# A two-layer trunk on eight cores: first projections taken from x times scale, the shift added as columns later

## The chip, the cores and the metric

One program runs on all 8 NeuronCores of one Trainium2 chip; cores 0 to 3 are one die, 4 to 7 the other. The cores don't talk to each other. Each does 768 tokens ("own x": three blocks of 256) through both layers; four of them start from a latent sequence's other half as well (512 tokens, "foreign x"), of which only the retention state is wanted; the other four do the same work on zeros. The metric is device microseconds of the slowest core.

## The reference, cut to what matters

```
sh1, sc1, g1, sh2, sc2, g2 = split(silu(cond) @ w_mod + b_mod, 6)
hmod = rms_norm(x, norm1) * (1 + sc1) + sh1
q, k, v, g, u, z = split(hmod @ w_in)                 # layer 0
o, s_fin = bidir_retention(q, k * dk**-0.5, v, log_gamma, s0)
ret = silu(g) * rms(o);  gm = gelu(u) * spatial_gate(norm(gelu(z)))
x = x + g1 * (concat(ret, gm) @ w_out)
x = x + g2 * (relu(modulated(x) @ w1)**2 @ w2)
# layer 1: short gated convolution in place of retention, then the same MLP
```

Here d_model is 1024, retention has four heads (q and k 128 wide, v 256), and u and z are 512 wide. The scale is folded with the norm's weight into one factor A = norm1 * (1 + sc1), so that hmod = x * rstd * A + sh1.

## The kernel before

Activations lie with channels on partitions, in eight tiles k of 128 channels by 768 tokens (512 with one condition, 256 with the other). Weights come in pieces of 128 x 4096 as bf16, converted on the way by loads that POOL issues in the order of `weight_stream` (L85). They land in a ring of eight 8 KB slots; a piece takes the slot that `free_order` names, once its last reader is done, and at most three pieces are under way (`load` in `pool_program`, L337).

Each engine has one program, written out by hand in order, with semaphores: `sp_program` (L307, loads of x and tables, stores), `pe_program` (L366), `act_program` (L930) and `dve_program` (L1264). An engine does its list strictly in order.

The front goes so. ScalarE squares x, TensorE sums the squares, ScalarE makes rstd. VectorE multiplies x by rstd into xr (L1332). TensorE multiplies the conditions by the modulation pieces, in halves: scale (0,1) and shift (0,0), first half, then second (`modulation`, L434 are warming matmuls between). VectorE adds the bias (L1276) and makes A (L1313); ScalarE and VectorE write hT = xr * A + shift, 512 and 256 columns each (L978, L1341). In between, four mask tables are made: exponentials on ScalarE into dec (L987), products and sums on VectorE (L1355, L1358).

q's product takes tile after tile of hT as they come (L453, L457): four tiles with the first half, four with the second. Then k's four units of 128 channels, u's four (`standing`), each unit 16 matmuls. k is copied to kf, turned by TensorE (`turned`, L475) and scaled into ksc by ScalarE and VectorE (L1377). The foreign x (xo, loaded by SP behind the last shift piece, L319) is squared, summed, normalized (L1386) and modulated into hoN beside u's units; then for four tiles of 128 tokens each TensorE makes foreign k and v (`other_kv`, eight matmuls of 512 columns a product) and sums the states (L542). z's six products follow, with their statistics on VectorE, six powers on POOL (L361) and the gate bias gb (L1442); then v, scores and outputs, g, and the rest of the two layers, which no line of the change touches.

Of the kernel before, what the change touches and what calls it, by code (L numbers as in the profile page):

```python
# [10 lines left out]
D = 1024  # L11
# [3 lines left out]
NSLOT = 8  # L15
INFLIGHT = 3
# [68 lines left out]
def weight_stream():  # L85

    s = [("mod", 0, 1, 0), ("mod", 0, 0, 0), ("in0", 0, IN0["q"]), ("mod", 0, 1, 1), ("mod", 0, 0, 1)]
    s += [("in0", 0, IN0[p]) for p in ("k", "u", "v0", "v1", "z", "g0")]
# [23 lines left out]
    free = [s[0], s[1], s[3], s[4]] + [("in0", 0, IN0[p]) for p in ("q", "u", "k")] + ["lent"]  # L112
    free += [("in0", 0, IN0[p]) for p in ("z", "v0", "v1")]
# [7 lines left out]
def _build(nc, counts):  # L121
# [39 lines left out]
    xT = sb("xT", [128, 8, NT])  # L161
    hT = sb("hT", [128, 8, HW], BF16)
    ring = [sb(f"ring{i}", [128, 4096], BF16) for i in range(NSLOT)]
    ident = sb("ident", [128, 128])
# [24 lines left out]
    pos["at"] = at_tq  # L189
    kso = sb("kso", [128, 2, 512], BF16)  # L190
    vo = sb("vo", [128, 2, 1024], BF16)
# [17 lines left out]
    qdT = sb("qdT", [128, 2, 4, 512], BF16)  # L209
    ksc = sb("ksc", [128, 6, 2, 512], BF16)  # L210
# [6 lines left out]
    pos["at"] = at_u + 6144  # L217
    kf = sb("kf", [128, 2, NT])

    pos["at"] = at_qk  # L220
# [8 lines left out]
    xo = sb("xo", [128, 2, 8, 256])  # L229
    triT = sb("triT", [128, 384])  # L230
    tp = sb("tp", [128, 2, 384])
    ip = sb("ip", [128, 2, 384])
    dec = sb("dec", [128, 2, 384])
    qrow = sb("qrow", [128, 2, 256])
    pos["at"] = zone + 16384
    sqo = sb("sqo", [128, 8, 256], BF16)
# [8 lines left out]
    Sin_now = sb("Sin_now", [128, 8, 256], BF16)  # L245
    pos["at"] = at_S
# [36 lines left out]
    where = {"lent": NSLOT - 1}  # L283
    fill = {}
    for i, key in enumerate(stream):
        s = i if i < NSLOT - 1 else where[free_order[i - NSLOT + 1]]
        where[key] = s
        fill[key] = sum(1 for k in stream[:i] if where[k] == s) + 1
# [18 lines left out]
    def sp_program(sp):  # L307
# [29 lines left out]
    def pool_program(pool):  # L337
        def load(i):
            if i == 0:
                for k in (0, 2, 4):  # L340
                    pool.wait_ge(*ld[f"x{k}"].at(0))
            if i >= INFLIGHT:
                pool.wait_ge(*piece_ready(stream[i - INFLIGHT]))
            if i >= NSLOT - 1:
                old = free_order[i - NSLOT + 1]
                pool.wait_ge(*(ve if old[0] == "mod" and old[1:3] in MOD_ROWS else mm).at("piece", old))
            kind, l, *rest = stream[i]
# [14 lines left out]
        for i in range(15, NP):  # L362
# [3 lines left out]
    def pe_program(pe):  # L366
# [48 lines left out]
        def standing(p, key, m, b):  # L415

            w = piece(("in0", 0, IN0[p]))
            for gi in (1, 0):
                a, b_, c = GRPS[gi]
                claim(b + gi)  # L420
                group(PS[b + gi][:, 0:b_ - a], [(w[:, k, m % 4 * 128:(m % 4 + 1) * 128], hT[:, k, a:b_]) for k in range(8)]
# [15 lines left out]
        for half in range(2):  # L437
            keep_warm((5, 7)[half], (6, 10)[half])
            modulation(0, 1, half, 6)
            keep_warm((5, 7)[half], (4, 16)[half])  # L440
            modulation(0, 0, half, 7)
            keep_warm((5, 6)[half], (20, 5)[half])
# [5 lines left out]
            for k in range(4 * half, 4 * half + 4):  # L448
                pe.wait_ge(*ac.at("h", 0, k))
                pe.wait_ge(*ve.at("h", 0, k))  # L450
                for m in range(4):
                    wt = w[:, k, m * 128:(m + 1) * 128]
                    inst = pe.matmul(PS[4 + m // 2][:, m % 2 * 256:m % 2 * 256 + 256], wt, hT[:, k, 512:768], start=(k == 0 and m % 2 == 0),  # L453
# [3 lines left out]
                    inst = pe.matmul(PS[m][:, :], wt, hT[:, k, 0:512], start=(k == 0), stop=(k == 7))  # L457
                    if k == 7:
                        inst.then_inc(*mm.up("q", m, 0))
        mm.mark("piece", ("in0", 0, IN0["q"]))  # L460
        for m in range(4):
            readers[m] = [ac.at("qT", m)]
            readers[4 + m // 2] = [ac.at("qTB", m)]


        def turned(m):
# [4 lines left out]
            pe.wait_ge(*ac.at("kf", m))  # L471
            for jt in range(2):
                for blk in range(3):
                    t = 2 * blk + jt
                    inst = pe.transpose(PS[6 + jt][:, blk * 128:(blk + 1) * 128], kf[:, m % 2, t * 128:(t + 1) * 128], ident[:, :])  # L475
# [4 lines left out]
        def other_stats(b, bk):  # L480
            claim(bk)
            pe.wait_ge(*ac.at("sqo", b))
            group(PS[bk][:, 0:256], [(ones_bf[:, :], sqo[:, k, :]) for k in range(8)]).then_inc(*mm.up("osum", b))
            readers[bk] = [ac.at("oln", b)]

        def k_unit(m):
            b = kbank[m]
            standing("k", ("k", m), m, b)
            for i in range(2):
                readers[b + i] = [ac.at("kf", m)]  # L490
# [8 lines left out]
        k_unit(0)  # L499
        k_unit(1)  # L500
        k_unit(2)
        turned(0)
        k_unit(3)
        turned(1)
        pe.wait_ge(*piece_ready(("in0", 0, IN0["u"])))
        u_unit(0)
        turned(2)
        u_unit(1)
        other_stats(0, 3)
        turned(3)  # L510
        u_unit(2)
        other_stats(1, 1)
        u_unit(3)
# [3 lines left out]
        def other_kv(t):  # L517
            lhs = lambda k: hoN[:, t // 2 % 2, k, t % 2 * 128:(t % 2 + 1) * 128]
# [4 lines left out]
            moving("k", ("ko", t), lhs, b)  # L523
            readers[b] = [ve.at("kso", t)]
            if t > 0:
                other_states(t - 1)
            for hv in range(2):
                if t == 0:
                    pe.wait_ge(*piece_ready(("in0", 0, IN0[f"v{hv}"])))
                b = obank[("vo", t, hv)]  # L530
                moving(f"v{hv}", ("vo", t, hv), lhs, b)
                readers[b] = [ac.at("vo", t, hv)]

        def other_states(t):
            if t == 0:
                for b in range(4, 8):
                    claim(b)
            r = t % 2
            pe.wait_ge(*ve.at("kso", t))
            pe.wait_ge(*ac.at("vo", t, 1))  # L540
            for h in range(4):
                inst = pe.matmul(PS[4 + h][:, 0:256], kso[:, r, h * 128:(h + 1) * 128], vo[:, r, h * 256:(h + 1) * 256],  # L542
                                 start=(t == 0), stop=(t == 3), skip_group_check=True)
                if t == 3:
                    inst.then_inc(*mm.up("So", 3, h))
            if t < 3:
                inst.then_inc(*mm.up("So", t))
            for h in range(4):
                readers[4 + h] = [ve.at("Sin", h)]

        for t in range(4):
            other_kv(t)
        mm.mark("piece", ("in0", 0, IN0["k"]))
        mm.mark("piece", "lent")
# [90 lines left out]
        pe.wait_ge(*piece_ready(("in0", 0, IN0["z"])))  # L645
        z_group(0)
        other_states(3)
        for t in range(1, 6):
            z_group(t)
            if t >= 4:  # L650
# [279 lines left out]
    def act_program(act):  # L930
# [42 lines left out]
        def h_out(half):  # L973
            act.wait_ge(*ve.at("Amod", 0, 0, half))
            act.wait_ge(*ve.at("mod", 0, 0, half))
            for k in range(4 * half, 4 * half + 4):
                act.wait_ge(*ve.at("xr", k))
                act.activation(hT[:, k, 0:512], xr[:, k, 0:512], AF.Identity, scale=Amod[:, 0, k, 0:1],  # L978
                               bias=mod[0][:, k, 0:1]).then_inc(*ac.up("h", 0, k))

        h_out(0)
        act.wait_ge(*ve.at("tri"))
        for h in range(4):
            if h > 0:
                act.wait_ge(*ve.at("mask", h - 1))
            for d in range(2):
                act.activation(dec[:, d, :], tp[:, d, :], AF.Exp, scale=lgB[:, 4 * d + h:4 * d + h + 1]).then_inc(*ac.up("decay", h, d))  # L987
        h_out(1)
# [6 lines left out]
        for m0 in (0, 2):  # L995
            act.wait_ge(*mm.at("q", m0 + 1, 1))
            for m in (m0, m0 + 1):
                act.activation(qk[:, m, 0, 512:768], PS[4 + m // 2][:, m % 2 * 256:m % 2 * 256 + 256], AF.Copy).then_inc(*ac.up("qTB", m))

        def q_out(m):  # L1000
            act.wait_ge(*ve.at("qdT", m))
            act.activation(qk[:, m, 0, 0:512], PS[m][:, :], AF.Copy).then_inc(*ac.up("qT", m))

        def k_out(m):
            b = kbank[m]
            act.wait_ge(*mm.at("k", m, 1))
            if m >= 2:
                act.wait_ge(*mm.at("kt", m - 2))
                act.wait_ge(*ve.at("kT", m - 2))
            act.activation(kf[:, m % 2, 512:768], PS[b + 1][:, 0:256], AF.Copy).then_inc(*ac.up("kf", m))  # L1010
            act.wait_ge(*mm.at("k", m, 0))
            act.activation(kf[:, m % 2, 0:512], PS[b][:, :], AF.Copy).then_inc(*ac.up("kf", m))

        def k_turned(m):
            act.wait_ge(*mm.at("kt", m))
            for d in range(2):
# [4 lines left out]
        def other_square(b):  # L1021
            act.wait_ge(*ld[f"xo{b}"].at(0))
            if b > 0:
# [831 lines left out]
```

## Time and profile before

| what | value |
|---|---|
| three runs | 665.11, 737.27, 744.64 us; median 737.27 |
| profiled execution | 661.8 us; its slowest core (5) has a span of 660.8 |
| spans of the cores | 657.3 to 660.8 us, granted clock 0.987 to 0.994 |
| busy on core 5 | TensorE 624.8, VectorE 369.4, ScalarE 313.3, POOL 45.2 us |
| moved by DMA | 93.04 MB, 141 GB/s over the span |

Times in rows are microseconds from the span's start, unless they are marked ns. A timeline merges like instructions in a row; "x4" is their count, the second column the time from the first's start to the last's end. What stands in brackets is the engine's idle time before and what ended it. A POOL row `ring<-...` is the issue of a piece; where it waited for DMA, the piece three places earlier had just landed. Matmuls are pipelined, so a row of them overlaps the next by a little.

### The profile page before, as it was taken

To read this page: it belongs to the slowest core of one execution; us is meant where nothing else is said; L and a number is where in the kernel's file an instruction comes from. 1 tells how busy PE (TensorE), PEld (TensorE's weight loads), DVE (VectorE), ACT (ScalarE), POOL (GpSimd) and SP (SyncE) were. 2 spreads that over 40 slices of the span, in tenths; PEclk is the share of its full clock that TensorE was granted. 3 is DMA by queue.
4 is the path that set the end of the run, shared out by engine and by line. 5 is a ranking of instruction groups with operands and counts; after the bars stand their busy time and mean duration, and the time that the engine had idled before them with its cause. 6 is when DMAs were issued, how large, how long until landed. Compare 5 with 4: busy or idle time off the path is not lost.

```text
span 660.8 us, 12270 instructions; the slowest of 8 cores (657.3 to 660.8 us)
## 1 busy us (share of the span) xinstructions
PE 624.8 (95%) x4207; PEld 373.5 (57%) x4207; DVE 369.4 (56%) x782; ACT 313.3 (47%) x563; POOL 45.2 (7%) x87
## 2 busy tenths in 40 slices
PE   0699999999999999999999999999999999999994
PEld 0255654566656656656566656666565565444584
DVE  0265543854744476667996115988857666312134
ACT  0746754566515497776121114333668777411011
POOL 1000001200101000000000000000000000000000
PEclk9989999999899999999999999999999999999998
DMA  8999998825999997593999999899955487530013
GB/s 225 163 170 209 228 181 141 150 96 115 192 167 169 174 171 132 93 164 72 162 176 171 174 173 169 143 165 180 160 113 112 81 134 138 104 73 1 0 63 130
DMA packets 18877, 93.04 MB, mean 141 GB/s; under 512 B 2432, under 2 KB 6912, under 8 KB 9216
## 3 DMA queue, kind: packets, MB, share of 16 engines
q0 software_dynamic: 11088, 78.78, 70.3%
q1 hardware_dynamic: 7728, 13.47, 6.3%
q8 instruction: 35, 0.57, 0.4%
q14 instruction: 26, 0.21, 0.1%
HBM read 164.73 MB, written 6.29 MB: 259 GB/s over the span
## 4 chain that ended last, share of the span: by engine, by line
PE 88%; DMA 4%; DVE 3%; issue 2%; ACT 1%; DVEq 0%; SPq 0%; POOL 0%; ACTq 0%; POOLq 0%
PE ps L725 53%; PE ps L377 17%; PE ps L907 13%; DMA ring<-l_w_mod 3%; PE ps L434 2%; DMA xT<-xin 2%; PE ps L457 1%; PE ps L453 1%; DVE bst L1426 1%; DVE xT L1669 0%; PE ps L395 0%; PE ps L575 0%; PE ps L475 0%; ACT sqo L1025 0%; PE ps L542 0%
## 5 line engine op out<-in xcount | busy, mean ns | idle before, releaser
L725 PE MATMUL ps<-hT,ring 128*128 128x512 bf16 (+1 forms) x1408 | 231.7, 326 | 0.5 <-DVE wbias L1600 0.3
L725 PEld LDWEIGHTS ps<-hT,ring 128*128 128x128 bf16 x1408 | 137.4, 98 | 90.6 <-issue 1.0
L1602 DVE TENSOR_TENSOR tq<-ps,rstd 128x256 f32<-128x256 f32 (+1 forms) x160 | 87.0, 555 | 60.5 <-ACT aT L1204 37.5
L1201 ACT ACTIVATE rl<-tq,wbias 128x256 f32<-128x256 f32 (+1 forms) x128 | 76.6, 608 | 27.0 <-DVE tq L1602 25.8
L725 PE MATMUL ps<-aT,ring 128*128 128x512 bf16 (+1 forms) x512 | 84.2, 326 | 0.0
L907 PE MATMUL ps<-aT,ring 128*128 128x512 bf16 (+1 forms) x512 | 83.9, 326 | 0.0
L1296 DVE SCALAR_TENSOR_TENSOR prod<-ring,scB 128x1024 bf16<-128x1024 bf16 x64 | 76.0, 1217 | 0.0
L1189 ACT ACTIVATE hT<-xT,Amod 128x256 bf16<-128x256 f32 (+1 forms) x48 | 26.9, 607 | 89.7 <-DVE xT L1566 89.7
L907 PEld LDWEIGHTS ps<-aT,ring 128*128 128x128 bf16 x512 | 50.1, 98 | 33.5
L725 PEld LDWEIGHTS ps<-aT,ring 128*128 128x128 bf16 x512 | 49.9, 98 | 32.3
L1566 DVE SCALAR_TENSOR_TENSOR xT<-ps,mod,xT 128x256 f32<-128x256 f32 (+1 forms) x48 | 28.6, 614 | 53.7 <-PE ps L725 52.2
L1204 ACT ACTIVATE aT<-rl 128x768 bf16<-128x768 f32 x64 | 54.1, 845 | 5.9
L377 PE MATMUL ps<-hT,ring 128*128 128x256 bf16 (+1 forms) x256 | 45.3, 334 | 0.3 <-DVE mod L1276 0.2
L1678 DVE SCALAR_TENSOR_TENSOR xT<-ps,mod,xT 128x512 f32<-128x512 f32 (+1 forms) x16 | 9.9, 618 | 62.3 <-PE ps L907 60.2
L377 PEld LDWEIGHTS ps<-hT,ring 128*128 128x128 bf16 x256 | 25.4, 100 | 15.9 <-issue 1.8
L377 PE MATMUL ps<-ring,hT 128*128 128x512 bf16 x144 | 33.5, 379 | 0.0
L350 POOL DMA_DIRECT2D ring<-l_ffn_w x32 | 16.9, 528 | 229.3 <-PE ps L725 127.3
L1254 ACT ACTIVATE tq<-xT 128x512 f32<-128x512 f32 (+1 forms) x12 | 6.3, 523 | 51.2 <-DVE xT L1678 41.6
L394 PE MATMUL ps<-nsq,ones_bf 128*128 128x256 bf16 x22 | 6.8, 309 | 19.6 <-DVE ip L1270 18.5
L725 PE MATMUL ps<-mixT,ring 128*128 128x256 bf16 (+1 forms) x128 | 23.4, 326 | 0.0
L943 ACT ACTIVATE nsq<-xT 128x768 bf16<-128x768 f32 x20 | 16.3, 833 | 13.6 <-DVE xT L1566 12.7
L377 PEld LDWEIGHTS ps<-ring,hT 128*128 128x128 bf16 x144 | 14.0, 98 | 14.0
(150 smaller groups left out, 641.5 us busy)
## 6 DMA issues: line engine op xcount, KB each, us to landing
ring<-l_ffn_w POOLq DMA_DIRECT2D x32, 1024.0 KB, 14.2
ring<-l_w_mod POOLq DMA_DIRECT2D x24, 1024.0 KB, 16.8
ring<-l_w_in POOLq DMA_DIRECT2D x14, 1024.0 KB, 18.3
xT<-xin SPq DMA_DIRECT2D x4, 768.0 KB, 11.1
ns<-Sfp SPq DMA_DIRECT2D x12, 256.0 KB, 2.9
ring<-l_w_out POOLq DMA_DIRECT2D x4, 768.0 KB, 11.8
xo<-xoth SPq DMA_DIRECT2D x2, 1024.0 KB, 19.0
ring<-l_w_out POOLq DMA_DIRECT2D x2, 1024.0 KB, 14.4
```

The costliest lines, as they stand in the source:

```text
L350: pool.dma_start(out=ring[where[stream[i]]][:, 0:n], in_=src).then_inc(*slot[where[stream[i]]].up(i, by=16))
L377: inst = pe.matmul(out, l, r, start=(i == 0), stop=(i == n - 1))
L434: pe.matmul(PS[b][:, :], ones_bf[:, :], ones_bf[:, :].unsqueeze(1).broadcast_to([128, 4, 128]), start=True, stop=True)
L725: inst = pe.matmul(PS[b][:, 0:width], w[:, k, m * 128:(m + 1) * 128], rhs(k), start=(first and k == ks[0]), stop=(last and k == ks[-1]))
L907: inst = pe.matmul(PS[b][:, 0:b_ - a], w[:, k, :], aT[:, k, a:b_], start=(k == 0), stop=(k == 31))
L943: act.activation(nsq[:, k % 2, :], xT[:, k, :], AF.Square).then_inc(*ac.up("nsq", n, k))
L1189: act.activation(hT[:, mg, a:b_], xT[:, mg, a:b_], AF.Copy, scale=Amod[:, l * 2 + ni, mg, c:c + 1]).then_inc(*ac.up("h", n, mg, gi))
L1201: act.activation(rl[:, m % 2, a:b_], tq[m % 3][:, a:b_], AF.Relu, bias=wbias[2 * l][:, m, c:c + 1]).then_inc(*ac.up("relu", l, m, gi))
L1204: act.activation(aT[:, m, :], rl[:, m % 2, :], AF.Square).then_inc(*ac.up("a", l, m))
L1296: dve.scalar_tensor_tensor(prod[:, c, :], w[:, j, :], 1.0, scB[:, c, :], OP.mult, OP.mult, accum_out=macc[:, r, j, c:c + 1]).then_inc(*ve. ...
L1566: dve.scalar_tensor_tensor(xT[:, mg, a:b_], PS[pbank[key + (mg,)] + gi][:, 0:b_ - a], mod[l][:, which * 8 + mg, c:c + 1], xT[:, mg, a:b_], ...
L1602: dve.tensor_tensor(out[:, a:b_], PS[b][:, 0:b_ - a], rstd[:, a:b_], OP.mult).then_inc(*ve.up(*sig, gi))
```

## The change

q, k and u are linear in hmod, so they are now computed from hx = xr * A, without the shift, and the shift goes through the same weights as two columns (one per condition): `bias_columns` multiplies the pieces of k, q and u by the shift, which VectorE copies behind hT's 768 columns. q, k and u stay as f32 copies (q0, k0, uT) until the bias is there; then ScalarE adds it (`q_final`, `k_final`, as gelu's bias for u), and VectorE adds it in making qdT. hT itself, for z, v and g, is made later from a second product x * rstd (`x_again` into xn).

With it the stream is put in another order (scale half 0, q, scale half 1, k, u, the two shift halves, v, z, g0), the foreign x is loaded by POOL behind the first five pieces, five ring slots serve the first pieces (k0 and the foreign h take the other three for the time being), two mask tables come before q's second half and two after, foreign k is done for all four tiles first, then the halves of v, and the transposes of k are spread over these and z.

```diff
-    s = [("mod", 0, 1, 0), ("mod", 0, 0, 0), ("in0", 0, IN0["q"]), ("mod", 0, 1, 1), ("mod", 0, 0, 1)]
-    s += [("in0", 0, IN0[p]) for p in ("k", "u", "v0", "v1", "z", "g0")]
+    s = [("mod", 0, 1, 0), ("in0", 0, IN0["q"]), ("mod", 0, 1, 1)] + [("in0", 0, IN0[p]) for p in ("k", "u")]
+    s += [("mod", 0, 0, 0), ("mod", 0, 0, 1)] + [("in0", 0, IN0[p]) for p in ("v0", "v1", "z", "g0")]
...
+    free = [s[0], s[2], s[5], s[6]] + [("in0", 0, IN0[p]) for p in ("q", "u")] + ["lent5", "lent6"]
+    free += [("in0", 0, IN0["k"]), "lent7"] + [("in0", 0, IN0[p]) for p in ("z", "v0", "v1")]
...
-        sp.wait_ge(*piece_ready(("mod", 0, 0, 1)))
-        for b in range(2):
-            sp.dma_start(out=xo[:, b, :, :], in_=xoth[b]).then_inc(*ld[f"xo{b}"].up(0, by=16))
-        sp.wait_ge(*ve.at("mask", 3))
-        sp.wait_ge(*ac.at("qdec"))
+        sp.wait_ge(*piece_ready(("in0", 0, IN0["v1"])))
+        sp.wait_ge(*mm.at("u", 3, 0))
         sp.dma_start(out=SinF[:, :, :], in_=s0[:, :, :]).then_inc(*ld["s0"].up(0, by=16))
+        sp.wait_ge(*mm.at("So", 1, 3))
         sp.dma_start(out=gbB[:, :, :], in_=gb_d[:, :, :]).then_inc(*ld["gb"].up(0, by=16))
...
-        for i in range(15):
+        for i in range(5):
             load(i)
-            if i == 11:
+        for b in range(2):
+            pool.dma_start(out=xo[:, b, :, :], in_=xoth[b]).then_inc(*ld[f"xo{b}"].up(0, by=16))
+        for i in range(5, 11):
+            load(i)
...
-        for i in range(15, NP):
+        for i in range(11, NP):
             load(i)
```

In TensorE's program, from k on:

```diff
+        for m in range(4):
+            k_unit(m)
         pe.wait_ge(*piece_ready(("in0", 0, IN0["u"])))
+        for m in range(4):
+            u_unit(m)
+        modulation(0, 0, 0, 4)
+        other_stats(0, 6)
+        other_stats(1, 7)
+        keep_warm(3, 14)
+        modulation(0, 0, 1, 5)
+        pe.wait_ge(*ve.at("sh", 0))
+        bias_columns("k", 6)
+        bias_columns("q", 7)
+        bias_columns("u", 4)
...
         for t in range(4):
+            other_k(t)
...
+        for hv in range(2):
+            for t in range(4):
+                other_v(hv, t)
+                if t > 0:
+                    other_states(hv, t - 1)
+                elif hv > 0:
+                    other_states(0, 3)
+                if (hv, t) in ((0, 3), (1, 1), (1, 3)):
+                    turned(hv + t // 2 - (hv == 0))
...
         z_group(0)
-        other_states(3)
+        other_states(1, 3)
         for t in range(1, 6):
             z_group(t)
+            if t == 2:
+                turned(3)
```

In ScalarE's:

```diff
+        hx_out(0)
+        decay(0)
+        decay(1)
+        hx_out(1)
+        decay(2)
+        for m in range(4):
+            q_out(m)
+        decay(3)
+        k_out(0)
...
+        u_out(0)
+        u_out(1)
+        other_square()
+        u_out(2)
+        u_out(3)
+        other_rms(0)
+        other_rms(1)
+        other_h(0, (0, 1, 2, 3))
+        h_out(0)
+        other_h(0, (4, 5))
+        other_h(1, (4, 5))
+        k_final(0)
+        h_out(1)
```

In VectorE's:

```diff
+        decay_mask(0)
+        decay_mask(1)
+        hx_out(1)
+        q_out(0)
+        q_out(1)
+        decay_mask(2)
+        k_out(0)
+        decay_mask(3)
...
+        u_out(2)
+        other_square()
+        u_out(3)
+        other_norm(0)
+        other_norm(1)
+        dve.wait_ge(*ac.at("qdec"))
+        dve.tensor_scalar(qdec[:, :, :, :], qdec[:, :, :, :], colsT[:, 8:9], None, OP.mult).then_inc(*ve.up("qmask"))
+        modulation(0, 0, 0, 4)
+        other_h(1, (0, 1, 2, 3))
+        h_out(0)
+        for k in range(4, 8):
+            x_again(k)
+        modulation(0, 0, 1, 5)
+        dve.wait_ge(*ve.at("mod", 0, 0, 1))
+        dve.tensor_copy(hT[:, :, 768:770], mod[0][:, 0:8, :]).then_inc(*ve.up("sh", 0))
+        other_h(0, (6, 7))
+        other_h(1, (6, 7))
+        bias_out("k", 4, 6)
...
```

## Rows read from the trace of the kernel before

**Rows 1.** The page's part 4, shares of the chain of waits by engine, whole span.
```profile
PE 88%; DMA 4%; DVE 3%; issue 2%; ACT 1%; DVEq 0%; SPq 0%; POOL 0%; ACTq 0%; POOLq 0%
```

**Rows 2.** The chain in order of time, core 5: start us, us, what.
```profile
54.84 0.27 PE ps L453
...
60.20 7.80 PE ps L377 x48
...
68.00 0.65 PE ps L475 x6
...
93.11 0.44 PE ps L542 x4
```

**Rows 3.** Timeline of TensorE, core 5: start us, us, instructions, count [idle before <-releaser].
```profile
86.05 7.07 PE L377 MATMUL ps<-ring,ring 128*128 128x512 bf16 x32
...
108.08 1.89 PE L377 MATMUL ps<-ring,hT 128*128 128x512 bf16 x8
...
125.75 0.38 PE L640 MATMUL ps<-wsT,zn 128*128 128x128 bf16 x4 [0.21 <-ACT v_tok L1106]
...
166.12 0.94 PE L377 MATMUL ps<-scT,ring 128*128 128x2 bf16 x32
```

**Rows 4.** Timeline of POOL, core 5: issues of weight pieces and the waits before them.
```profile
33.11 0.53 POOL L350 DMA_DIRECT2D ring<-l_w_mod  x1 [6.19 <-DMA ring<-l_w_mod]
...
39.60 0.53 POOL L350 DMA_DIRECT2D ring<-l_w_in  x1 [5.96 <-DMA ring<-l_w_in]
...
51.48 0.53 POOL L350 DMA_DIRECT2D ring<-l_w_in  x1 [5.76 <-DMA ring<-l_w_mod]
```

**Rows 5.** Timeline of VectorE in the first 60 us, core 5.
```profile
29.42 3.56 DVE L1332 TENSOR_TENSOR xr<-xT,rstd 128x768 f32<-128x768 f32 x4 [10.77 <-ACT lgB L961]
...
34.43 1.38 DVE L1341 TENSOR_SCALAR hT<-xr,Amod,mod 128x256 bf16<-128x256 f32 x4 [0.25 <-DVE mod L1276]
...
39.36 0.96 DVE L1355 TENSOR_TENSOR dec<-dec,ip 128x768 f32<-128x768 f32 x1
...
42.50 0.96 DVE L1355 TENSOR_TENSOR dec<-dec,ip 128x768 f32<-128x768 f32 x1 [1.32 <-ACT dec L987]
...
50.86 0.24 DVE L1313 SCALAR_TENSOR_TENSOR Amod<-mod,vecBT 128x4 f32<-128x4 f32 x2
```

**Rows 6.** Timeline of VectorE from 52 to 128, core 5.
```profile
68.77 1.14 DVE L1377 TENSOR_SCALAR ksc<-ps,kd 128x384 bf16<-128x384 f32 x2 [1.19 <-PE ps L475]
...
80.81 2.35 DVE L1386 TENSOR_TENSOR xo<-xo,rstd 128x1024 f32<-128x1024 f32 x2
...
119.57 0.70 DVE L1442 TENSOR_TENSOR ps<-ps,gbB 128x512 f32<-128x512 f32 x1
...
122.16 1.23 DVE L1475 CAST Sin_now<-SinF 128x2048 bf16<-128x2048 f32 x1
```

**Rows 7.** Timeline of ScalarE from 52 to 128, core 5.
```profile
53.77 2.94 ACT L978 ACTIVATE hT<-xr,mod,Amod 128x512 bf16<-128x512 f32 x4 [5.08 <-DVE mod L1276]
...
82.80 2.08 ACT L1039 ACTIVATE ring<-xo,mod,Amod 128x256 bf16<-128x256 f32 x4
...
84.78 0.37 ACT L1032 ACTIVATE rstd<-ps 128x256 f32<-128x256 f32 x1
...
85.24 0.42 ACT L1034 ACTIVATE rstd<-rstd 128x256 f32<-128x256 f32 x1
```

**Rows 8.** Busy time by microsecond, core 5: PE, PEld, DVE, ACT, POOL, granted clock, DMA, GB/s.
```profile
31.00:32.00 1.00, 0.00 (x0) 0.00 (x0) 1.00 (x2) 0.49 (x3) 0.00 (x0) 1.00 0.98 164
...
33.00:34.00 1.00, 1.00 (x33) 0.82 (x31) 0.40 (x5) 0.00 (x0) 0.53 (x1) 0.50 1.21 172
...
38.00:39.00 1.00, 1.00 (x4) 0.39 (x3) 1.00 (x2) 0.29 (x1) 0.00 (x0) 0.50 1.01 180
```

**Rows 9.** DMA issues: what, engine, count, KB each, us to landing.
```profile
ns<-Sfp SPq DMA_DIRECT2D x12, 256.0 KB, 2.9
...
gbB<-gb SPq DMA_DIRECT2D x1, 256.0 KB, 30.8
```

More of the change, by code:

```diff
@@ L488, in k_unit @@
             standing("k", ("k", m), m, b)
-            for i in range(2):
-                readers[b + i] = [ac.at("kf", m)]
+            readers[b] = [ac.at("k0", m)]
+            readers[b + 1] = [ve.at("k0", m)]
         def u_unit(m):
@@ L522, in other_kv @@
             b = obank[("ko", t)]
-            moving("k", ("ko", t), lhs, b)
+            moving("k", ("ko", t), other_lhs(t), b)
             readers[b] = [ve.at("kso", t)]
[L525 to L532, printed above, removed]
@@ new lines, in other_states @@
+        def other_states(hv, t):
+            b = 4 + hv
+            if t == 0:
+                claim(b)
+            pe.wait_ge(*ve.at("kso", t))
+            pe.wait_ge(*ac.at("vo", hv, t))
+            for i in range(2):
+                h = 2 * hv + i
+                inst = pe.matmul(PS[b][:, i * 256:(i + 1) * 256], kso[:, t, h * 128:(h + 1) * 128], vo[:, t % 2, i * 256:(i + 1) * 256],
+                                 start=(t == 0 and i == 0), stop=(t == 3), skip_group_check=True)
+            inst.then_inc(*mm.up("So", hv, t))
+            readers[b] = [ve.at("Sin", 2 * hv + 1)]
@@ L557, in v_group @@
+        mm.mark("piece", "lent7")
         def v_group(i):
@@ L1004, in k_out @@
[L1004 to L1012, printed above, removed]
+            k_out(1 + d)
+        k_out(3)
@@ new lines, in other_h, with h_out @@
+        def other_h(b, ks):
+            act.wait_ge(*ve.at("mod", 0, 0, ks[0] // 4))
+            act.wait_ge(*ve.at("xon", b, ks[0] // 4))
+            for k in ks:
+                act.activation(hoN[:, b, k, :], xo[:, b, k, :], AF.Identity, scale=Amod[:, 0, k, 0:1],
+                               bias=mod[0][:, k, 0:1]).then_inc(*ac.up("ho", b))
+        def h_out(half):
+            act.wait_ge(*ve.at("mod", 0, 0, half))
+            for k in range(4 * half, 4 * half + 4):
+                act.wait_ge(*ve.at("xn", k))
+                if k == 0:
+                    act.wait_ge(*ve.at("mask", 3))
+                act.activation(hT[:, k, 0:512], xn[:, k % 4, 0:512], AF.Identity, scale=Amod[:, 0, k, 0:1],
+                               bias=mod[0][:, k, 0:1]).then_inc(*ac.up("h", 0, k))
@@ new lines, in u_out, with k_final @@
+        def u_out(m):
+            act.wait_ge(*mm.at("u", m, 0))
+            act.activation(uT[:, m, 0:512], PS[ubank[m]][:, :], AF.Copy).then_inc(*ac.up("u", m))
+        def k_final(m):
+            if m == 0:
+                act.wait_ge(*ve.at("bias", "k"))
+            act.wait_ge(*ve.at("k0", m))
+            act.wait_ge(*ac.at("k0", m))
+            for a, b_, c in GRPS:
+                act.activation(k0[:, m, a:b_], k0[:, m, a:b_], AF.Identity, bias=wbias[0][:, 4 + m, c:c + 1]).then_inc(*ac.up("kb", m))
@@ L1054, in act_program @@
+        u_out(0)
[11 more added lines that the diff above has]
+        h_out(1)
+        k_final(1)
+        for m in range(4):
+            q_final(m)
+            vo_out(0, m)
+            if m == 1:
+                k_final(2)
+            if m == 3:
+                k_final(3)
         k_turned(0)
-        k_out(3)
+        vo_out(1, 0)
@@ L1332, in x_rms, with hx_out @@
                 dve.tensor_tensor(xr[:, k, :], xT[:, k, :], rstd[:, :], OP.mult).then_inc(*ve.up("xr", k))
-        def h_out(half):
-            for i, which in enumerate((1, 0)):
-                modulation(0, which, half, 6 + i)
-            dve.wait_ge(*ve.at("mod", 0, 0, half))
+        def hx_out(half):
+            modulation(0, 1, half, 6)
             dve.wait_ge(*ve.at("Amod", 0, 0, half))
@@ L1340, in h_out, with x_again @@
             for k in range(4 * half, 4 * half + 4):
-                dve.tensor_scalar(hT[:, k, 512:768], xr[:, k, 512:768], Amod[:, 0, k, 1:2], mod[0][:, k, 1:2], OP.mult, OP.add
+                dve.tensor_scalar(hx[:, k, 512:768], xr[:, k, 512:768], Amod[:, 0, k, 1:2], None, OP.mult).then_inc(*ve.up("hx", k))
+        def x_again(k):
+            if k >= 4:
+                dve.wait_ge(*ac.at("h", 0, k - 4))
+                dve.wait_ge(*ve.at("h", 0, k - 4))
+            dve.tensor_tensor(xn[:, k % 4, :], xT[:, k, :], rstd[:, :], OP.mult).then_inc(*ve.up("xn", k))
+        def h_out(half):
+            dve.wait_ge(*ve.at("mod", 0, 0, half))
+            dve.wait_ge(*ve.at("xn", 4 * half + 3))
+            dve.wait_ge(*ve.at("mask", 3))
+            for k in range(4 * half, 4 * half + 4):
+                dve.tensor_scalar(hT[:, k, 512:768], xn[:, k % 4, 512:768], Amod[:, 0, k, 1:2], mod[0][:, k, 1:2], OP.mult, OP.add
                                   ).then_inc(*ve.up("h", 0, k))
@@ L1352, in dve_program, with decay_mask @@
         dve.wait_ge(*ve.at("ind"))
-        for h in range(4):
+        def decay_mask(h):
             dve.wait_ge(*ac.at("decay", h, 1))
@@ L1408, in dve_program @@
+        q_final(0)
+        other_k(2)
+        q_final(1)
+        other_k(3)
+        q_final(2)
+        q_final(3)
+        k_final(0)
+        k_final(1)
         k_turned(0)
-        k_out(2)
+        k_final(2)
         k_turned(1)
-        k_out(3)
-        u_out(0)
+        k_final(3)
         k_turned(2)
-        u_out(1)
-        k_turned(3)
-        u_out(2)
-        other_norm(0)
-        u_out(3)
-        other_norm(1)
-        for t in range(4):
-            other_k(t)
         def z_stats(t):
```

336 lines of the change are left out of this document (179 added, 157 removed).

## The prediction

> **What bounds the kernel now.** I read the shares of the chain of waits first: TensorE holds 88% of it [rows 1], so time falls only where TensorE works less or waits less. Next comes the chain in order of time at the front: the second half of q's product starts at 54.84, k's units follow at 60.20 [rows 2], the products of the foreign x at 86.05, the first z product at 108.08 [rows 3]. From 54.84 on TensorE hardly pauses. Ahead of that it waits for modulation pieces: POOL's wake-ups show that the second piece of the stream has landed at 33.11, the third at 39.60, the fifth at 51.48 [rows 4], 6.1 apart. Then come the timelines of VectorE and ScalarE, which price what the change moves [rows 5 to 7]. The reader should see there that much of the foreign x's work now runs beside k's and u's products. All sums are for core 5, the slowest.
>
> The sum is made against the profiled execution's 661.8 us (span 660.8, 1.0 around it). That is 3.3 under the lowest run shown, 665.11, and 75.5 under the median, 737.27; the forecast is for executions like the profiled one.
>
> **The front.** In the new order q is the second piece, landed at 33.11 rather than 39.60, and the scale's second half the third, at 39.60 rather than a place later; u is the fifth, at 51.48 [rows 4]. What q's second half now waits for is no landing, though, but VectorE, which has two mask tables ahead of it. It ends the first xr at 32.98 (29.42 + 3.56), has the first scale at about 33.5, does four hx (1.38: 34.9), four xr (3.56: 38.5), two small scalings (38.7), the first table, and starts the second 3.14 later (42.50 - 39.36, of which it waits 1.32 for ScalarE's exponentials): 41.85, with 1.8 of work to 43.65. Modulation and scale take 0.6 to the end of the scale's row; ScalarE's first hx 0.73 (2.94 over 4) [rows 5, 7]. So the second half starts at about 45.1 and takes the 5.36 from 54.84 to 60.20 [rows 2]: 50.45, **9.7 earlier**.
>
> Then k and u: eight units at 2.60 (three in 7.80), 20.8, to 71.25. Before, 25.9 lay between 60.20 and 86.05, since four groups of transposes (0.65 each), two foreign statistics (0.88 each, as four such matmuls take 0.44) and a short wait lay there [rows 2, 3]. So u is done **14.8 earlier**. The evictions stay ahead: per unit of 2.60 they take ScalarE and VectorE less than 1 each.
>
> **What comes behind u.** Here the change gives it back. TensorE does the shift's first half (0.8), two statistics (1.75), 14 warming matmuls (0.216 each, 3.0) and the shift's second half (0.8): done at 77.6. Then it must wait for the shift columns in hT. They stand at the end of a list of VectorE's that can't start before the first statistic is done, at 71.25 + 0.8 + 0.88 = 72.95:
> - logarithm and exponential on ScalarE 0.88 (84.78 to 85.66), with hand-overs: 73.95 [rows 7];
> - two normalizations of the foreign x, 2.35 each: 78.65 [rows 6];
> - qdec times the mask, 2048 columns f32, which the trace doesn't have: 1.23 as the copy of 2048 columns, or 2.35 as two products of 1024 with two inputs. I take 1.2, as it has one input tensor like the copy: 79.85 [rows 6];
> - the shift's sum 0.3, four foreign h and four own h, 1.38 each four: 82.9 [rows 5];
> - four more xr, into a buffer that ScalarE empties. ScalarE starts at 80.2 with four foreign h (2.08) and has its first own h (0.73) at 83.0, so VectorE runs from 83.1 to 86.65 [rows 5, 7];
> - the second shift and its copy into hT, 0.4: 87.1.
>
> The Trainium skill, page "VectorE: DVE Perf Modes", section "The perf-mode tier table", gives 1227 ns for a scaling of 2048 f32 columns in SBUF; by it the sum stays as it is, while by the slower bound it would be 1.1 longer.
>
> So TensorE stands still for about **9.5**. Three groups of bias columns, 32 two-column matmuls each, cost what a modulation's 32 do, 0.8 [rows 3]: 89.6. Then come 12 products, 7 pairs of state matmuls and three groups of transposes. Of the 22.03 from 86.05 to 108.08, 3 x 0.44 were states, 20.7 products; with 7 x 0.22 and 3 x 0.65 that is 24.2 [rows 2, 3]. z starts at **113.8, 5.7 later**. ScalarE's new work beside it (k and q with bias, eight tiles of about 0.9, four own h, and eight evictions of 0.6) is some 15 of these 24 and stays beside it.
>
> **z.** The fourth transposes (0.65, less two state matmuls, 0.22) stand in it, and VectorE gets 1.14 more [rows 6] in a row of statistics that already ends last: TensorE waits at 125.75 [rows 3]. About **+1.0**; bounds 0.4 and 2.
>
> **The clock.** On core 5, TensorE was idle from 31 to 32 with the granted clock at 1.00, and from 33 to 39 it worked at 0.50 [rows 8], the level of 1.2 GHz. A pause of 9.5, followed by two-column matmuls, should do that again; six microseconds at that level would cost three, three would cost one and a half. I take **+2.1**, bounds 0 and 3. The Trainium skill, page "TensorE: Matmul & The Clock Gate", section "HAM oscillation — how this bites in real kernels", says that the matmuls behind a long pause start at the lower clock; by it the sum keeps the 2.1, without it the time would be 668.5. The trace's fall to 0.50 agrees with it.
>
> **Edits at nothing.** The foreign x in the weight queue: its two loads stand behind u and ahead of the first shift piece. Each reads half the source bytes of a piece, so that piece lands some 6 later, at about 64; it is wanted at 71.25, and k's and u's products hide it; without them it would cost up to 6. Ring slots 5 to 7 go to k0 and the foreign h, so v's first piece waits for the first shift's use (72) and lands near 80, a piece's time later; it is wanted at 96.5, and the products of the foreign k hide it. Pieces behind g0 now stand on POOL behind z's six powers, at about 129; the first gate modulation used its piece at 166.12 [rows 3] and will come later still, a cover of some 40. SP holds s0 until v1 has landed, near 88, and z wants it at 118; the state stores stand behind gb there, but the states come later. The two mask tables that move behind q's second half, gelu's bias and the copies that change engines lie beside TensorE's work, which is 20.8 of units there.
>
> **Sum:** 5.7 + 1.0 + 2.1 = +8.8: 670.6, 1.3% slower. From z on, ring slots come free as TensorE gets on, so the shift is carried to the end.
>
> **Rivals.**
> - *TensorE goes straight through.* If the list behind u is no bound, TensorE has the shift at 77.6, ends the bias columns at 80 and starts z at 104.2: 3.9 earlier, with z's 1.0, 659. For it: VectorE works faster than its rows where waits are in them. Against it: the links add up to 14 us from their rows, on one engine in its written order. It takes a list under 5. 8%.
> - *gb comes late* (much slower). SP now issues gb when the last foreign state is done, 2 behind z's start, at 116. Before, VectorE first added it at 119.57, 11.5 behind z's start [rows 6], so it has some 9.4. It landed after 30.8, a store of the same size after 2.9 [rows 9]. At 30.8, z's row and TensorE behind it wait 21 more: 692; it decides from 9.4 on. Against it: before, it stood behind s0 and several weight pieces, and at 116 few should be under way. 7%.
> - *The front doesn't move* (slower too; the reorder doesn't do what it says). If the tables hold q's second half where it was, as ScalarE and VectorE alternate in them, the 9.7 is gone: 680. For it: each table waits for the one before [rows 5]. Against it: only two of four stand there now, and they start no later than before. 7%.
>
> **How the numbers follow.** The likeliest case, 78%, gives **670.6**, its own range 665 to 676 by the bounds of the clock (-2.1, +0.9), of z (-0.6, +1), of qdec (+1.1) and some 2 for hand-overs in a list of a dozen links. To hold 8 in 10 the range is 661 to 680: it takes in the third rival, reaches most of the way to the first and leaves out the second. 2% is 13.2, about what a measurement of this kernel can tell from no change: 648.6 and 675.0. Faster by more would need 10 beyond what the first rival gives: 0.03. Slower: the second and third rival, 0.14, and 0.04 from the upper end of the likeliest case: 0.18. Within: 0.79.
>
> **What would show it.** q's second half near 45 and u done near 71; then a pause of TensorE of 8 to 11, released by VectorE's copy of the shift, with 0.50 behind it in the granted clock; z near 114 to 116. If TensorE waits there for a ring piece instead, or gets the columns before 80, I am wrong in the list behind u; if u is done after 75, in the front; if VectorE waits for gb, the second rival is right.

## The result, and the profile after

The changed kernel takes 696.15 us (median of four, 695.88 to 697.27); the kernel before, beside it, took 664.94 and 665.11. The ratio is **1.0468 [1.0445, 1.0491]**: 4.7% slower, where 670.6 (1.3%) was forecast and the range ended at 680. Executions of either kernel in which a pair of cores or more has a much lower mean clock are left out of every comparison; the one profiled here is in, though all its cores except 2 and 3 show a granted clock of 0.81 for 4 to 15 us between 56 and 74 and again between 100 and 121, and e0 below, the same kernel without that, gives 691.2 and 691.6.

The shares of the chain of waits, whole span, of the kernel after; they answer to [rows 1]:

```profile
PE 79%; DVE 6%; DMA 6%; issue 4%; ACT 3%; SPq 0%; DVEq 0%; ACTq 0%
PE ps L759 50%; PE ps L394 14%; PE ps L941 12%; DMA ns<-Sfp 4%; DMA vecBT<-vecB 2%; DVE xr L1404 1%; PE ps L412 1%; DVE xo L1498 1%; DVE bst L1573 1%; PE ps L472 0%; PE ps L411 0%; ACT nsq L977 0%; DVE xT L1817 0%; SPq L322 0%; DVE gtmp L1666 0%
```

TensorE has lost nine points of the chain, and a transfer that was nowhere in it holds 4%: ns<-Sfp, the stores of the retention states. The list of TensorE's waits (its longest, for the first sums of squares, stood in the kernel before too and is left out) says how that transfer reaches TensorE (us in total, times, longest; slowest core 1):

```profile
...
PE ps L394 <- DVE hT L1547: 9.7, 1, 9.7
PE ps L603 <- DVE PT L1634: 9.3, 1, 9.3
PE ps L394 <- ACT rstd L1204: 5.8, 3, 4.8
...
```

The first of these is the pause that was forecast. The other two lie behind z, and the engines that they name had waited themselves: ScalarE for a free buffer, "ACT Sfp L1186 <- DMA ns<-Sfp: 20.8, 2, 11.5", and VectorE for ScalarE.

To see where the time goes, I cut the span at four points of TensorE's work: the first product of foreign k, the first z product, the fifth gating product (L640 before, L668 after) and the first g product. Columns: stretch, its length, busy time of PE, PEld, DVE, ACT and POOL, granted clock, DMA share, GB/s. Before, core 5, then after, core 3, which had no 0.81 in its front:

```profile
86.05:108.08 22.03, 22.03 (x110) 10.58 (x109) 6.13 (x10) 10.46 (x16) 1.01 (x2) 1.00 1.02 175
108.08:125.75 17.67, 17.46 (x97) 8.63 (x96) 12.56 (x34) 9.93 (x16) 5.77 (x9) 1.00 0.74 125
125.75:155.98 30.23, 30.12 (x209) 20.02 (x210) 20.66 (x35) 18.80 (x38) 0.58 (x2) 1.00 0.42 113
```

```profile
89.21:115.65 26.44, 26.44 (x134) 13.21 (x132) 13.49 (x25) 19.71 (x36) 1.58 (x3) 0.92 0.69 125
115.65:134.54 18.89, 17.91 (x102) 9.15 (x100) 14.70 (x38) 12.53 (x23) 5.78 (x9) 1.00 0.10 20
134.54:184.90 50.36, 34.43 (x209) 20.88 (x209) 20.62 (x35) 18.42 (x38) 1.64 (x4) 0.83 0.79 150
```

Foreign k begins 3.2 later, its stretch is 4.4 longer, z's 1.2: 8.8 so far, the size that was forecast. The third stretch is **20.1 longer**, with the same 209 matmuls: they are busy 4.3 longer, as the granted clock falls to 0.83 in the mean, and 15.8 is waiting. The last column but one points at the reason. Before, the DMA engines are busy for 0.74 of z's stretch and 0.42 of the next. After, they rest during z (0.10) and are busy for 0.79 of the next. The timeline of POOL, core 1, shows what they do there, and that of ScalarE what it costs:

```profile
137.13 1.44 POOL L378 TENSOR_TENSOR bst<-bst,mhalf 128x1 f32<-128x1 f32 x1 [2.30 <-DVE bst L1577]
138.52 1.11 POOL L363 DMA_DIRECT2D ring<-l_w_mod  x2
139.61 0.55 POOL L363 DMA_DIRECT2D ring<-l_w_in  x1
149.91 0.53 POOL L363 DMA_DIRECT2D ring<-l_w_mod  x1 [9.75 <-PE ps L603]
157.01 0.53 POOL L363 DMA_DIRECT2D ring<-l_w_mod  x1 [6.57 <-DMA ring<-l_w_mod]
```

```profile
143.88 0.60 ACT L1186 ACTIVATE Sfp<-ps 128x512 f32<-128x512 f32 x1
...
163.55 0.60 ACT L1186 ACTIVATE Sfp<-ps 128x512 f32<-128x512 f32 x1 [11.50 <-DMA ns<-Sfp]
...
176.16 0.60 ACT L1186 ACTIVATE Sfp<-ps 128x512 f32<-128x512 f32 x1 [9.31 <-DMA ns<-Sfp]
```

The five pieces that now stand behind z's sixth power (numbers 11 to 15 of the stream, counted from 0) leave POOL from 138.52 on; before, the same five left it at 85.48, 92.81, 108.78, 109.33 and 123.75. SP issues the twelve state stores from 144.55 on, so they run beside these pieces. There are three Sfp buffers; the fourth state waits until the first store has landed. These are the times to landing of the twelve stores, least, median and most, before (core 5) and after (core 1):

```profile
DMA to landing us min/median/max: 2.1/2.9/21.7
```

```profile
DMA to landing us min/median/max: 2.2/11.6/28.8
```

The median of after mixes two kinds: five stores issued when no piece is under way (176.8 to 189.5) land after 2.2 to 3.1, the seven beside pieces after 11.6 to 28.8.

The 21.7 of before is the lesson that was missed. Taken one by one, the first nine stores of before, issued from 129.8 to 154.3, land after 4.8 at most; only the first two of them ran beside a piece, number 15, which lands at 133.5. The last three, issued from 156.5 on, behind two weight pieces that leave POOL at 155.38 and 155.93, take 12.7 to 21.7. No state comes behind them, so nobody waits. The trace of before thus showed the price, in a place where it cost nothing.

### The profile page after: what moved, and what is told of

The parts are those of the page before. It is cut to its first block, busy times and chain, and to the rows that moved or that the text cites. A ratio compares the mean times of both kernels' runs of the same rounds, so it can differ in the third digit from the quotient of the medians.

```text
span 694.8 us, 12557 instructions; the slowest of 8 cores (687.8 to 694.8 us)
## 1 busy us (share of the span) xinstructions
PE 633.2 (91%) x4289; PEld 377.0 (54%) x4289; DVE 384.8 (55%) x810; ACT 323.0 (46%) x582; POOL 46.3 (7%) x89
## 4 chain that ended last, share of the span: by engine, by line
PE 79%; DVE 6%; DMA 6%; issue 4%; ACT 3%; SPq 0%; DVEq 0%; ACTq 0%
PE ps L759 50%; PE ps L394 14%; PE ps L941 12%; DMA ns<-Sfp 4%; DMA vecBT<-vecB 2%; DVE xr L1404 1%; PE ps L412 1%; DVE xo L1498 1%; DVE bst L1573 1%; PE ps L472 0%; PE ps L411 0%; ACT nsq L977 0%; DVE xT L1817 0%; SPq L322 0%; DVE gtmp L1666 0%
## 5 line engine op out<-in xcount | busy, mean ns | idle before, releaser
L759 PEld LDWEIGHTS ps<-hT,ring 128*128 128x128 bf16 x1408 | 137.4, 98 | 90.6 <-issue 1.0
L394 PE MATMUL ps<-ring,hT 128*128 128x512 bf16 x144 | 37.1, 407 | 0.0
L394 PE MATMUL ps<-hT,ring 128*128 128x2 bf16 (+2 forms) x224 | 24.8, 257 | 10.2 <-DVE hT L1547 9.7
L394 PE MATMUL ps<-ring,ring 128*128 128x512 bf16 x96 | 26.4, 435 | 0.0
L394 PEld LDWEIGHTS ps<-hT,ring 128*128 128x128 bf16 x224 | 14.9, 100 | 17.9 <-issue 11.0
L411 PE MATMUL ps<-nsq,ones_bf 128*128 128x256 bf16 x22 | 6.8, 308 | 19.5 <-ACT nsq L977 19.5
L394 PE MATMUL ps<-hx,ring 128*128 128x512 bf16 (+1 forms) x128 | 23.6, 353 | 0.0
## 6 DMA issues: line engine op xcount, KB each, us to landing
ns<-Sfp SPq DMA_DIRECT2D x12, 256.0 KB, 11.6
```

The costliest lines, as they stand in the source:

```text
L394: inst = pe.matmul(out, l, r, start=(i == 0), stop=(i == n - 1))
L759: inst = pe.matmul(PS[b][:, 0:width], w[:, k, m * 128:(m + 1) * 128], rhs(k), start=(first and k == ks[0]), stop=(last and k == ks[-1]))
```

## The experiments

The theory, A: the time beyond the forecast comes from the five pieces, which POOL now issues while the state stores run; the stores then land late and hold ScalarE and TensorE. The rivals: the loss comes from the pause and the 0.50 behind it, or it comes with what the new front computes. An open point within A is whether the stores' bytes or their turns on the DMA engines set the delay. Times of the kernel before were taken beside the runs: 661.55 with e1 to e4, 661.47 (median of seven, 660.85 to 662.08) with e0, e5, e6 and the first series of e7, 661.6 (median of four) with its second. e1 to e4 rest on one execution each.

**e1: the pieces made small.** Pieces 11 to 15 read 32 of their 4096 columns, so the first layer's gates and g's second half are not computed from their weights. Their order and waits stay; POOL fills the first two slots with zeros ahead of the loads, 3.5 each, which the cut below leaves out.

```diff
...
+            if 11 <= i < 16:
+                n, src = 32, src[:, 0:32]
```

> The changed kernel, but the five pieces behind g0 (two gate modulations, g1, two more gate modulations) are loaded with 32 columns instead of 4096, the rest of their slots being zeros or old weights: the same issues at the same places in POOL's list, without their bytes. Theory A (these pieces, issued at 138 behind z's six powers, fill the DMA engines while the retention states are stored, so the three state buffers aren't free and ScalarE waits 20.8): ScalarE waits under 1 for state stores, the stretch from the fifth gating product to the first g product falls from 50 to about 30, and the time from 696 to 674 to 678. Theory B (the stretch is slow for TensorE's granted clock or another order in the list): it stays at 690 or more. Theory C (the stores are slow by themselves, as they stand behind gb in SP's queue): the waits for stores stay.

Measured: 671.92 against 661.55. ScalarE waits for no store, stores land after 2.3 in the median, and the stretch behind z is what it was before. Times to landing (least, median, most) and the stretch, core 1:

```profile
DMA to landing us min/median/max: 2.2/2.3/22.8
...
134.63:164.85 30.22, 30.11 (x208) 20.02 (x209) 20.66 (x35) 18.80 (x38) 8.29 (x9) 1.00 0.26 81
```

The pause of 9.7 and the 0.50 behind it are still there. So the 20 come from the pieces' bytes beside the stores, not from the pause or the clock behind it. What is left, +10.4, is the forecast's sum within 1.6.

**e2: the stores made small.** Each state store writes 16 of 256 columns; the rest of the state output is not written.

```diff
-  ...[:, :, :], in_=Sfp[f % 3][:, :, :]
+  ...[:, :, 0:16], in_=Sfp[f % 3][:, :, 0:16]
```

> The changed kernel, but each of the twelve state stores writes 16 of its 256 columns per row; the outputs of the states are incomplete. The issues and their waits stay. Theory A in its plain form (a store's bytes share the engines with three pieces under way): a sixteenth of the bytes lands in 3 to 5 instead of 11.6 (median), the waits of ScalarE fall under 3 and the time to 675 to 680. Theory A in its other form (each engine of the sixteen serves the pieces' queue in long turns, so a store waits its turns whatever its size): the median to landing stays near 10 and the time above 688. Theory B: no change, 696.

Measured: 689.59. ScalarE's wait for stores stays:

```profile
ACT Sfp L1186 <- DMA ns<-Sfp: 19.8, 2, 11.0
```

and the row of the DMA issues (KB each, median us to landing):

```profile
ns<-Sfp SPq DMA_DIRECT2D x12, 16.0 KB, 10.2
```

A store of a sixteenth of the bytes, in as many packets (272 each), takes 10.2 in the median, the whole ones 11.6 and, on core 5 of e0, 10.6. The medians mix stores with and without company. Taken one by one in the order of issue, the seven beside pieces take 18.3, 27.8, 25.6, 11.4, 14.7, 11.1 and 9.2 here, and 18.9, 28.8, 26.8, 12.6, 14.8, 11.6 and 11.6 whole. So its own bytes are a small part of what a store waits for.

The kept traces also settle what sets the delay. These are the packets and MB that the pieces' queue (q0) and SP's queue, the stores' (q1), moved while both had work, after, core 1, from 150 to 173, and in e2, core 4, from 145 to 166:

```profile
q0 software_dynamic: 493, 3.65, 94.0%
q1 hardware_dynamic: 492, 0.49, 7.6%
...
q0 software_dynamic: 459, 3.37, 98.8%
q1 hardware_dynamic: 459, 0.03, 3.1%
```

The two queues take turns, packet for packet, whatever the packets hold. The Trainium skill, page "DMA: Bandwidth & Descriptors", section "Queues, rings and completion order", says that each DMA engine takes turns between its queues, one packet at a time; the 493 beside 492 agree with it. While a store's 272 packets go by, 272 of the pieces' go too, at 23 us for 493: some 12.7 for one store (an estimate from these rows), and stores queue behind each other. In e1 the pieces' queue moves 700 packets from 138 to 166 (core 1), but only 0.11 MB: the turns are short, and the stores land after 2.3 in the median. What holds the first store back for some 4 us before its packets begin is not shown.

**e3: the kernel before, with this one move.** Pieces 11 to 14 leave POOL behind z's powers; all else is the kernel before.

```diff
-        for i in range(15):
+        for i in range(11):
...
-        for i in range(15, NP):
+        for i in range(11, NP):
```

> The kernel before with one part of the change alone: on POOL the four loads with numbers 11 to 14 stand behind z's six powers, where they are in the changed kernel, instead of ahead of them. Ring, order of the pieces and all else as before. Theory A: five pieces start at 124 and fill the engines to 155, beside stores from 130 on; ScalarE waits 10 to 20 for stores, the time is 675 to 683 instead of 662. Theory B and C: the loads have a cover of 40 to their use, and the time stays within 1 of 662.

Measured: 681.1 against 661.55, **+19.5**, with the front as before. ScalarE's wait for stores and TensorE's waits on core 3, and then the stretches of z and behind it:

```profile
ACT Sfp L1114 <- DMA ns<-Sfp: 20.8, 2, 13.0
...
PE ps L575 <- DVE PT L1486: 10.8, 1, 10.8
PE ps L377 <- ACT rstd L1132: 4.3, 3, 3.4
```

```profile
106.15:123.80 17.65, 17.47 (x97) 8.66 (x96) 12.53 (x34) 9.91 (x16) 5.78 (x9) 1.00 0.05 6
123.80:175.00 51.20, 36.35 (x209) 21.65 (x210) 20.71 (x35) 18.64 (x38) 1.65 (x4) 0.80 0.77 147
```

The same picture as after the whole change: DMA at rest during z (0.05 against 0.74), then stores and pieces together. No new front is needed for it. 19.5 by this move alone and 10.4 without it (e1) make 29.9; the changed kernel in e0 stands 29.9 over 661.5.

**e0, the changed kernel again, and e4, the pause filled.** e4 keeps TensorE at work during the pause with 46 more warming matmuls.

```diff
         modulation(0, 0, 1, 5)
+        keep_warm(3, 46)
         pe.wait_ge(*ve.at("sh", 0))
```

> The changed kernel once more, as a control beside the next three. If TensorE's 0.81 in the front, which all of its first executions seem to have had on some cores and none of the kernels derived from it had, belongs to the execution and not to the kernel, it is gone here and the time is 689 to 692; if it belongs to the kernel, 696.

> The changed kernel with 46 more warming matmuls of 512 columns (9.9 at full clock) in TensorE's pause behind the shift's second half, so that it works on until the shift columns come. If the products of the foreign x were slow because of the pause: they keep a granted clock of 1.00, 24.2 from the first foreign k product to the first z product instead of 26 to 29, and the time falls by 2 to 5, to 691 to 694. If they were slow because all cores work densely (the clock of 0.81, which stood also in front of the pause): 0.81 stays or comes earlier, and the time doesn't fall or rises by 1 or 2.

Measured: e0 691.16 and 691.64, ratio 1.0454 [1.0433, 1.0475]; e4 689.76, less by about what executions of one kernel differ by (1.6 in e6). The cores of e4 say more. On three of them (3, 4, 7) the granted clock stays at 1.00, and foreign k's stretch is 24.1 to 24.4, as summed at full clock. On the other five it falls to 0.50, the level of 1.2 GHz, for some three microseconds, and the stretch is 25.8 to 26.1; in e0, with the pause, it is 25.4 to 27.1, 26.3 in the mean. So the clock behind the pause is worth 2.0 (forecast: 2.1), and filling the pause takes it away on three cores only. In e4's records by microsecond (core 1) it falls once TensorE has had the 96 two-column products of the bias, though it did not pause:

```profile
89.00:90.00 1.00, 1.00 (x46) 1.00 (x44) 0.17 (x1) 1.00 (x3) 0.00 (x0) 1.00 0.00 0
...
91.00:92.00 1.00, 1.00 (x4) 0.30 (x2) 0.00 (x0) 1.00 (x3) 0.98 (x3) 0.50 0.30 82
```

**e5: the five pieces early again.** Loads 11 and 12 leave POOL ahead of the powers, 13 and 14 behind the second, 15 behind the sixth; the order in which slots are handed on is adapted.

```diff
+        load(11)
+        load(12)
...
+            if t == 2:
+                load(13)
+                load(14)
...
-        for i in range(11, NP):
+        for i in range(15, NP):
```

> The changed kernel with one part undone as far as its ring allows: the piece behind g0 takes k's slot and stands on POOL ahead of z's powers, the next takes the foreign h's slot, also ahead, the two after them stand behind the second power (k0's slots, free after the last transposes), only the last behind the sixth. Theory A: the five pieces have landed by 150 to 155 instead of 170, ScalarE waits 0 to 5 for stores instead of 20.8, the time falls by 15 to 20 against the changed kernel, to 672 to 676. Theory B (the stretch is slow for the clock) or C (stores slow by themselves): within 3 of the changed kernel.

Measured: 673.91 and 675.57, ratio 1.0202 [1.0182, 1.0222]; 16.7 less than e0. Stores land after 3.3 in the median on core 5, the slowest; ScalarE waits for them 2.6 at most on any core. It stays some 3 above e1, and on cores 3 and 5 another wait explains it: gb, now beside pieces, lands after 12.7 (core 5), VectorE waits 1.7 and 2.4 for it, and z's stretch is 20.5 and 21.2 there, 18.9 on the six other cores.

**e6: the shift first.** The changed kernel's list behind u in another order: qdec's mask and the two modulations ahead of most foreign work, own h and `x_again` behind the shift columns; kso has another place for it. VectorE's part:

```diff
-        other_norm(0)
-        other_norm(1)
         dve.wait_ge(*ac.at("qdec"))
         dve.tensor_scalar(qdec[:, :, :, :], ...)
+        other_norm(0)
         modulation(0, 0, 0, 4)
-        other_h(1, (0, 1, 2, 3))
-        h_out(0)
-        for k in range(4, 8):
-            x_again(k)
         modulation(0, 0, 1, 5)
         dve.wait_ge(*ve.at("mod", 0, 0, 1))
         dve.tensor_copy(hT[:, :, 768:770], mod[0][:, 0:8, :])
         other_h(0, (6, 7))
+        other_norm(1)
+        other_h(1, (0, 1, 2, 3))
...
         other_k(0)
+        other_k(1)
+        h_out(0)
+        x_again(4)
+        other_k(2)
+        x_again(5)
...
```

> The changed kernel with the list behind u in another order: the two shift halves directly behind the statistics, the shift's copy behind the first normalization, the second normalization, own h and four more xr beside the foreign products (the buffer of the foreign k moved so that these xr can wait). My account of the pause (VectorE's list holds it): 9.7 of pause shrink to 1 to 4, z starts near 107 instead of 115 to 116, the time falls by 7 to 10. Rival (the same work only moves and VectorE or ScalarE hold up the foreign products, each with some 25 to 30 of work beside 24): z starts at 112 or later and the time falls by less than 4.

Measured: 682.03 (680.93 to 682.49), ratio 1.0307 [1.029, 1.0324]; 9.4 less than e0. The pause is gone (TensorE, core 7):

```profile
72.06 1.74 PE L394 MATMUL ps<-scT,ring 128*128 128x2 bf16 x64
73.67 1.89 PE L451 MATMUL ps<-ones_bf 128*128 128x512 bf16 x8
75.71 2.56 PE L394 MATMUL ps<-hT,ring 128*128 128x2 bf16 x96 [0.16 <-ACT ring L1060]
78.52 5.73 PE L394 MATMUL ps<-ring,ring 128*128 128x512 bf16 x18 [0.24 <-DVE xo L1502]
```

Foreign k starts at 78.2 to 79.1, in e0 at 88.3 to 90.2, and the loss behind z stays whole, with ScalarE waiting 21.5 for stores on core 7. The clock of 0.50 stays, too, on six of eight cores, behind the bias products: foreign k's stretch is 27.9 to 28.2 there and 26.3 to 26.5 on the two others. So the pause comes from VectorE's list, and the loss behind z does not hang on it.

**e7: both.**

> Both of these: loads early and the shift first. If the two losses add up, the time falls by 23 to 30 against the changed kernel, to 660 to 667, about that of the kernel before: the front that comes 14.8 earlier then pays for what bias columns, spread transposes and a second xr cost. If early loads with a front that is 8 earlier meet the stores less or more, it shows in ScalarE's waits for stores: 0 to 5 expected.

Measured: five of six executions 682.4 to 683.9, one 747.4. In each at least one pair of cores has a mean clock near 0.95 or lower (cores 0 and 1 of the profiled one stand at 0.81 from 40 to 80). In the five these cores end at 679.2 to 682.8, the cores at full clock at 658.6 to 664.5. A second series:

> The kernel with both repairs (pieces loaded early, shift made first), run once more. In its first executions some pairs of cores had a granted clock of 0.81 for the whole front and ended at 679 to 681, while the others ended at 658.6 to 664.5. If the pairs at 0.81 belong to that chip or that hour, they are gone and the time is 660 to 665, about the kernel before. If they come with this kernel's denser front, some pairs are at 0.81 again and the slowest core ends near 680, though the kernel before beside it stays at 661 to 665.

Measured: 664.51, 665.04 and 665.18, ratio **1.0052 [1.0033, 1.0072]**; one more execution had one pair at a mean clock of 0.951 and took 681.4. Its stretches on core 5:

```profile
79.42:107.62 28.20, 26.37 (x128) 12.95 (x129) 20.18 (x41) 24.34 (x43) 2.31 (x4) 0.94 1.01 176
107.62:128.35 20.73, 18.07 (x102) 9.07 (x100) 14.69 (x38) 12.76 (x23) 6.36 (x10) 1.00 1.04 180
128.35:158.58 30.23, 30.12 (x209) 20.02 (x209) 20.66 (x35) 18.73 (x38) 0.58 (x2) 1.00 0.56 140
```

The two repairs take 26.4 off, against 16.7 and 9.4 alone, so they add up. What is left of the change is +3.4 by the ratio, half a per cent. On core 5 foreign k starts 6.6 earlier than in the kernel before, and its stretch is 6.2 longer and z's 3.1. The first of these now holds transposes, waits for ScalarE and VectorE, which do 24.3 and 20.2 there where they did 10.5 and 6.1, and some three microseconds at 0.50: on the five cores whose clock stays at 1.00 the stretch is 26.3 to 26.5, on the three others 28.1 to 28.2. In z's stretch, VectorE waits 1.9 for gb, which lands after 12.2. So what the faster front gains is paid back by the work that the change adds, the clock behind the bias products and gb. No version here beats the kernel before.

**Left open:** what brings the granted clock of 0.81. It lies on pairs of cores, and was read in the first profile of the changed kernel (all pairs but 2 and 3) and in e7's first (0 and 1), not in the profiles of e0 and e6. Whether the denser front invites it is not told apart.

## Why the prediction was wrong

- **The front** held: q's second half starts at 44.98 on core 1 (45.1 forecast), and u is done at 69.2 to 71.4 in e0 (71.25), at 73.64 on core 1 here, whose granted clock was 0.81 from 59 to 73. The rival in which the front doesn't move fell.
- **Behind u** held: TensorE pauses for 9.74, released by VectorE's copy of the shift, as the sum of some dozen rows had it (9.5). The row that the trace of before did not have, qdec times the mask, took 1.28 for the 1.2 taken. That the list was the bound is shown by e6, which reorders it and has no pause; so the rival in which TensorE goes straight through fell.

The list on VectorE, core 1, answers to [rows 6]; start, us:

```profile
76.58 4.63 DVE L1498 TENSOR_TENSOR xo<-xo,orstd 128x1024 f32<-128x1024 f32 x4 [4.26 <-ACT orstd L1054]
81.12 1.28 DVE L1539 TENSOR_SCALAR qdec<-qdec,colsT 128x2048 f32<-128x2048 f32 x1
...
85.66 3.56 DVE L1417 TENSOR_TENSOR xn<-xT,rstd 128x768 f32<-128x768 f32 x4 [0.26 <-ACT hT L1069]
...
89.47 0.18 DVE L1547 CAST hT<-mod 128x16 bf16<-128x16 f32 x1
```

- **The clock** held in size: 0.50 from within the pause until some microseconds into the foreign products, worth 2.0 by e0 and e4 (+2.1 forecast). Its cause held in part only: with the pause filled or gone, 0.50 still comes behind the two-column products on five of eight cores (e4) and six (e6).
- **z** held: +1.2 (+1.0), with TensorE's wait ahead of the fifth gating product at 0.98 where it was 0.21; ScalarE, which it waits for, had waited for VectorE's statistics.
- **gb comes late** fell: issued at 123.81, it landed after 2.5, beside DMA engines at rest. No piece was under way then, as the prediction had argued that few should be: the five had moved away. With them back, gb took 12.7 in e5 and 12.2 in e7 (core 5), and VectorE waited for it, 2.4 at most.
- **"Edits at nothing" failed, at the pieces behind g0.** The step placed them rightly, behind z's powers, named the gate modulation that uses them and a cover of 40, and this cover held: the first gate product is at 201.25 and waits for no piece. But it asked only who waits for the pieces, not what else is on the DMA engines at their new time. The state stores stand in the same paragraph, but only as queued behind gb on SP ("the states come later"). Sized from e3, the term priced at nothing is +19.5; 8.8 + 19.5 = 28.3 against 29.9 measured in e0.
- The rivals for "slower" looked at one transfer, gb, and none at the twelve stores; [rows 9] gave their median, 2.9, and not their longest landing, 21.7. So neither a chance nor the range had room for this loss.

## What to carry to other kernels

When an issue of transfers is moved, price two lists: who waits for these transfers, and which other transfers run at the new time and who waits for those. A small store with few buffers, on which an engine waits in its written order, is the one to look at. Its slowest landing in the trace of before, not its median, is the price to start from; beside large loads its packets count (272 turns here, 12.7), hardly its bytes. The DMA share by stage (0.74 and 0.42 before) shows where room was used and where it was free; a stage whose share falls to 0.1 has sent its traffic somewhere else.

## What the hardware showed that was not expected

- A 256 KB store beside weight pieces landed after 11.6 to 28.8, without them after 2.2 to 3.1 (after, core 1); one of 16 KB beside them took 9.2 to 27.8 (e2, core 4). The stores' queue and the pieces' queue moved 492 and 493 packets in the same 23 us, of 1 and some 7 KB each in the mean.
- The granted clock fell to 0.50 on five of eight cores behind 96 two-column matmuls, though TensorE had not paused; on the three others it stayed at 1.00 (e4). Foreign k's stretch behind is 1.6 to 1.7 shorter on these, in e6 and e7 as in e4.
- The granted clock stood at 0.81 on a pair of cores through the front of e7's first profile, while cores 2 and 3 beside it had 0.97 and 0.98; the spans of that pair were some 20 longer (680.9 and 681.2 against 659.3 to 662.6).
